# A diffusion backbone step on one core: the second gate's modulation blocks are summed on VectorE inside the up projection, and the input blocks come in another order

## The chip, the core and the metric

The kernel is one inference step of a hybrid diffusion backbone in fp32, written for one core of one Trainium2 chip. The core has TensorE (matmuls into PSUM), VectorE, ScalarE, GpSimd and SyncE, each with an instruction queue of its own, 16 DMA engines, and SBUF as on-chip memory. The queues meet only at semaphores. The metric is the device time in microseconds of one execution; a run is compared by the median of its times.

## The reference, cut to what matters

One layer works on 128 context tokens and 256 latent tokens (384 together), with D = 2048 channels. Both groups have the same weights and another conditioning vector.

```python
def ada_modulation(cvec, w_mod, b_mod):              # w_mod: 2048 x 12288
    m = jax.nn.silu(cvec) @ w_mod + b_mod
    return jnp.split(m[:, None, :], 6, axis=-1)
...
    sh1, sc1, g1, sh2, sc2, g2 = ada_modulation(cvec, lp['w_mod'], lp['b_mod'])
    h = rmsnorm(x, lp['n1']) * (1.0 + sc1) + sh1
    ... = split_columns(h @ lp['w_in'])              # three head groups: attention, convolution, RWKV
    y = jnp.concatenate([y_a, y_b, y_c], axis=-1) @ lp['w_out']
    x = x + g1 * y
    h2 = rmsnorm(x, lp['n2']) * (1.0 + sc2) + sh2
    x = x + g2 * conv_ffn(h2, lp['w_up'], lp['ffn_conv_w'], lp['ffn_conv_b'], lp['w_down'])
```

The modulation `m` has six parts of 2048 columns for two vectors (`c_ctx` and `c`). The first two are needed before the input projection, the third (`g1`) after the output projection, the fourth and fifth before the up projection, and the last (`g2`) only behind the down projection. Then follow an RMSNorm and the outputs.

## The kernel before

Five stages follow each other: the head and the input projection (called the front here), attention and convolution, the RWKV recurrences, the output projection, the feed-forward part (up projection, then down projection).

**Big matmuls.** Weights come from DRAM in pieces of 1 MB into a ring of four slots, all loaded by SyncE in stream order (`load`, L553). A piece is two parts. ScalarE copies each part of an input, output, up or down piece to a rounded format (`hi`, L1413), VectorE takes the difference to the original (`lo`, L1751), and TensorE multiplies three times (high by high, high by low, low by high: `three`, L858 to L860). The split buffers hold four parts (`SPLITS`), so a part's `hi` waits until TensorE has used the part four before. SyncE refills a ring slot when the part's `lo` is done.

**Modulation.** `w_mod` is cut into 12 blocks of 1024 columns. Two ways lead to a block. Ten of them go through the ring: 8 pieces a block, which TensorE reads raw in fp32 (`mod_part`, L890): the two condition vectors are the stationary operand (128 x 2), four column groups of 256 columns go to partitions 0, 32, 64 and 96 of one bank. SyncE refills the slot when TensorE has used it. The other two (`SUMS`, the blocks at places 5 and 8) come by GpSimd's queue, 16 loads of 512 KB a block into three slots; VectorE multiplies each by a column of the condition and adds it up (`mod_step`, L1775, one step per vector), and TensorE only sums the result over the partitions (`mod_sum`, L900). Then ScalarE copies the row out of PSUM (`mod_row`), TensorE turns it into columns (`mod_cols`, L909) and VectorE adds the bias (`mod_col`).

The order of all this is a table, `STREAM`: after the head (42 pieces: blocks 0 to 3 between the first parts of two input blocks), input pieces stand in the order of `IN_BLOCKS` (q, k, v, convolution gates, lora, rkv), and the modulation pieces left over are dealt among them, denser towards the end. `ORDER` is the order in which TensorE takes the parts: modulation pieces are pulled between the two parts of the input piece ahead of them. `STEPS_AT` deals VectorE's sum steps over the parts, `SUM_AT` says ahead of which part TensorE sums, `TAKE` when finished tiles are copied out of PSUM. VectorE also does the 31 taps of the convolution (`conv`, L1888 and L1891); they begin at `glu_end`, behind the last sum step:

```python
glu_end = ACC_END[max(it[0] for it in ITEMS if it[2] == "glu_a")] + LAG_TAKE
glu_end = max(glu_end, max(STEPS_AT) + 1)
```

**Gates.** Behind the front TensorE transposes the columns of both gates (L966), ScalarE copies them (L1492) and GpSimd writes four rows to DRAM (`G_dram`), from where SyncE broadcasts them to all partitions: the first gate for the output projection, the second early in the down projection (`gb2`).

**Up projection.** 22 pairs of blocks of 256 columns (`w` = 0 for u, 1 for the gate values), 8 parts a pair, each part 24 matmuls of 128 x 384. The products of a pair lie in four banks, in two sets that alternate. Per pair ScalarE copies u out, VectorE does a convolution of width 3 (L2235 to L2237), ScalarE the SiLU, VectorE the product (L2245, L2246). VectorE's queue has the splits of a block of four parts ahead of that block's other work. GpSimd has nothing to do there.

## Time and profile before

| | |
|---|---|
| median of 3 runs | 2163.44 us (2159.55 to 2168.05) |
| profiled execution | 2162.47 us, of it 2160.6 us from the first to the last instruction |
| TensorE busy | 2054.3 us (95%) |
| VectorE busy | 1111.2 us (51%) |
| ScalarE busy | 726.6 us (34%) |
| GpSimd busy | 195.2 us (9%) |
| DMA | 342.98 MB, mean 159 GB/s |
| TensorE's granted clock | 0.987 of full speed |

A line of the profile names an engine, an operation and the program's names of what it writes and reads (`out<-in`), with the number of instructions, the mean time of one, the idle time of the engine ahead of it and what ended that. PE is TensorE and PEld its weight loads, DVE VectorE, ACT ScalarE, POOL GpSimd, SP SyncE. An fp32 matmul that isn't split beforehand (the modulation) leaves two records. Matmuls overlap: their durations are modelled, and the distance between two starts is what one costs in a dense stream.

### The profile page before, as it was taken

The numbers are of one execution on the slowest core, as the hardware profiler recorded it, in microseconds if no ns is written. First come the engines' busy times: TensorE is split into PE (matmuls) and PEld (weight loads), VectorE is DVE, ScalarE is ACT, GpSimd is POOL, SyncE is SP. The second block draws the span as 40 slices with busy tenths as digits, with TensorE's granted clock in tenths as the row PEclk, the third lists the DMA queues.
The fourth block names the chain that finished last, engine by engine and source line by source line (L and its number), as shares of the span: only waits on it lengthen the run. The fifth ranks groups of instructions, "written<-read, shape, count | busy, mean of one in ns | idle before, by whom it ended". The sixth has DMA issues, their size and how long they took to land.

```text
span 2160.6 us, 43778 instructions
## 1 busy us (share of the span) xinstructions
PE 2054.3 (95%) x19191; PEld 1815.0 (84%) x19191; DVE 1111.2 (51%) x1875; ACT 726.6 (34%) x1224; POOL 195.2 (9%) x311
## 2 busy tenths in 40 slices
PE   5899999999878888899899999999999999999997
PEld 3579998777667777788899999999999998887886
DVE  2346657765757777534634434434344344445444
ACT  3232222223454444223433333333333333333433
POOL 1000000001235444200000000000000000000001
PEclk9999999999899999999999999999999999999999
DMA  9999878775110100362534343434343446343441
GB/s 367 370 339 325 292 281 294 273 264 187 45 32 9 27 9 14 135 237 78 194 118 136 118 135 119 134 120 134 121 132 123 130 126 246 122 137 100 134 134 61
DMA packets 205101, 342.98 MB, mean 159 GB/s; under 512 B 15037, under 2 KB 138739, under 8 KB 202800
## 3 DMA queue, kind: packets, MB, share of 16 engines
q1 hardware_dynamic: 198912, 318.37, 42.9%
q0 software_dynamic: 6000, 21.83, 2.8%
q8 instruction: 151, 2.47, 0.5%
q14 instruction: 38, 0.31, 0.0%
HBM read 332.62 MB, written 10.31 MB: 159 GB/s over the span
## 4 chain that ended last, share of the span: by engine, by line
PE 88%; DVE 6%; DMA 2%; issue 2%; ACT 1%; POOL 1%; SPq 0%; DVEq 0%; ACTq 0%; POOLq 0%
PE ps L858 25%; PE ps L860 25%; PE ps L859 25%; PE ps L897 3%; DMA ring<-in_w_mod_dram 2%; PE ps L1112 1%; PE ps L1104 1%; PE ps L1106 1%; PE ps L1122 1%; PE ps L1229 1%; PE ps L1171 0%; PE ps L1193 0%; PE ps L1024 0%; PE ps L1162 0%; POOL w_mix L726 0%
## 5 line engine op out<-in xcount | busy, mean ns | idle before, releaser
L1756 DVE TENSOR_TENSOR w_split<-ring,w_split 128x1024 fp32r<-128x1024 f32 x392 | 476.5, 1218 | 644.1 <-ACT w_split L1419 642.0
L1419 ACT ACTIVATE w_split<-ring 128x1024 fp32r<-128x1024 f32 x392 | 409.3, 1052 | 827.9 <-PE ps L860 632.3
L858 PE MATMUL ps<-h_split,w_split 128*128 128x384 f32 x1776 | 596.2, 336 | 0.3 <-DVE h_split L2201 0.3
L860 PE MATMUL ps<-h_split,w_split 128*128 128x384 f32 x1776 | 593.5, 334 | 0.0
L859 PE MATMUL ps<-h_split,w_split 128*128 128x384 f32 x1776 | 593.4, 334 | 0.0
L858 PEld LDWEIGHTS ps<-h_split,w_split 128*128 128x128 f32 x1776 | 333.4, 188 | 9.6 <-issue 7.4
L859 PEld LDWEIGHTS ps<-h_split,w_split 128*128 128x128 f32 x1776 | 333.5, 188 | 0.0
L860 PEld LDWEIGHTS ps<-h_split,w_split 128*128 128x128 f32 x1776 | 333.4, 188 | 0.0
L858 PE MATMUL ps<-w_split,h_split 128*128 128x512 f32 (+1 forms) x528 | 199.9, 379 | 0.8 <-DVE w_split L1756 0.7
L860 PE MATMUL ps<-w_split,h_split 128*128 128x512 f32 (+1 forms) x528 | 195.8, 371 | 0.0
L859 PE MATMUL ps<-w_split,h_split 128*128 128x512 f32 (+1 forms) x528 | 195.8, 371 | 0.0
L858 PE MATMUL ps<-w_split,a_split 128*128 128x512 f32 x348 | 136.7, 393 | 4.1 <-DVE h_f L2264 4.1
L859 PE MATMUL ps<-w_split,a_split 128*128 128x512 f32 x348 | 136.3, 392 | 0.0
L860 PE MATMUL ps<-w_split,a_split 128*128 128x512 f32 x348 | 136.3, 392 | 0.0
L858 PEld LDWEIGHTS ps<-w_split,h_split 128*128 128x128 f32 x528 | 99.7, 189 | 29.2 <-issue 9.7
L860 PEld LDWEIGHTS ps<-w_split,h_split 128*128 128x128 f32 x528 | 99.6, 189 | 17.4
L859 PEld LDWEIGHTS ps<-w_split,h_split 128*128 128x128 f32 x528 | 99.8, 189 | 16.0
L848 POOL TENSOR_TENSOR h_f<-h_f,ring 128x512 f32<-128x512 f32 x4 | 5.1, 1292 | 1108.1 <-DVE ring L2254 1108.0
L897 PE MATMUL ps<-ring,c 128*2 128x256 f32 x1280 | 84.7, 389 | 19.7 <-DMA ring<-in_w_mod_dram 19.6
L2275 DVE TENSOR_TENSOR a_split<-arena,a_split 128x384 fp32r<-128x384 f32 x58 | 32.3, 558 | 102.2 <-ACT a_split L1694 102.2
L858 PEld LDWEIGHTS ps<-w_split,a_split 128*128 128x128 f32 x348 | 65.8, 189 | 18.7 <-DVE h_f L2264 5.3
L1694 ACT ACTIVATE a_split<-arena 128x384 fp32r<-128x384 f32 x58 | 30.3, 525 | 152.2 <-PE ps L860 152.2
(383 smaller groups left out, 2598.1 us busy)
## 6 DMA issues: line engine op xcount, KB each, us to landing
ring<-in_w_up_dram SPq DMA_DIRECT2D x88, 1024.0 KB, 4.9
ring<-in_w_mod_dram SPq DMA_DIRECT2D x48, 1024.0 KB, 7.6
ring<-in_w_in_dram SPq DMA_DIRECT2D x46, 1024.0 KB, 7.4
ring<-in_w_down_dram SPq DMA_DIRECT2D x44, 1024.0 KB, 5.2
ring<-in_w_mod_dram SPq DMA_DIRECT2D x64, 512.0 KB, 7.8
ring<-in_w_out_dram SPq DMA_DIRECT2D x16, 1024.0 KB, 5.6
arena<-in_w_mod_dram POOLq DMA_DIRECT2D x21, 512.0 KB, 6.6
u_buf<-in_w_mod_dram POOLq DMA_DIRECT2D x11, 512.0 KB, 5.1
```

The lines of the kernel that those rows point to most:

```text
L858: mm(o_, lh, rh, start=start, stop=False)
L859: mm(o_, lh, rl, start=False, stop=False)
L860: return mm(o_, ll, rh, start=False, stop=stop)
L897: last = mm(ps[32 * g:32 * g + 2, MOD_BANK[i], 0:BLK], c2_t[:, 2 * q:2 * q + 2], w_raw[:, g, :], start=(q == 0), stop=(q == KT - 1))
L1104: mm(o_, Nm[z][half(c), h, :], blocks(turned, l, 1 - d), start=True, stop=True)
L1106: last = mm(o_, turned, blocks(ident[half(c), half(c)], l, d), start=True, stop=True)
L1112: last = mm(halves(ps[half(c), 4 * z + hp, 32 * i:32 * i + 32], l), XT[z][half(hp), c, 1, HD * i:HD * i + HD], blocks(XT[z][half(hp), c, 0 ...
L1122: last = mm(ps[half(c), 4 * z, toks(h)], TTm[z][half(c), slot(h), :], ZA[z][half(c), h, :, :].rearrange("p a b -> p (a b)"), start=True, s ...
L1419: AC(wh[k % SPLITS][:, 0:width(n)], arrived(n), ACT.Copy).then_inc(s_hi, 1)
L1694: AC(ah[i % 3], act[:, i % FT, :], ACT.Copy).then_inc(s_ah, 1)
L1756: V.tensor_tensor(wl[k % SPLITS][:, 0:w], arrived(n), wh[k % SPLITS][:, 0:w].bitcast(F32), ALU.subtract).then_inc(s_lo, 1)
L2275: V.tensor_tensor(al[i % 3], act[:, i % FT, :], ah[i % 3].bitcast(F32), ALU.subtract).then_inc(s_al, 1)
```

## The change

The modulation has ten blocks instead of twelve in the front; the two that are gone are those of `g2`, the last 2048 columns. `SUMS` are now the blocks at places 5 and 7, and `IN_SEQ` moves the last rkv block (number 18) ahead of the lora blocks. The last sum steps may come closer to their sum, the taps no longer wait for them, and the third load slot of the sums moves from the convolution's buffer to where the lora tiles will be, so ScalarE waits for the last step before it copies those.

The two blocks are computed in the up projection. GpSimd loads `w_mod` for them in 64 pieces of 128 x 512 (256 KB) into three slots, over constants that are not used any more. VectorE has a `gate_step` behind each split, for 32 of every 40 parts: 16 row pieces, two vectors each. Ahead of the pairs 6, 11, 16 and 21 TensorE sums 512 columns over the partitions (`gate_sum`), adds the bias by a matmul with the identity, ScalarE copies four rows of 128 columns for each vector, and GpSimd writes them to DRAM at once. `modcol` gets the bias of the gate from VectorE. Only the first gate is transposed behind the front, and the waits on its rows count two writes instead of four.

```diff
-N_MOD = 6 * D // MOD_W
-MOD_COLS = (0, 1, 2, 3, 6, 4, 7, 8, 5, 9, 10, 11)
-SUMS = (5, 8)
+N_MOD = 5 * D // MOD_W
+MOD_COLS = (0, 1, 2, 3, 6, 4, 7, 5, 8, 9)
+SUMS = (5, 7)
...
+IN_SEQ = (0, 1, 2, 3, 4, 5, 7, 8, 9, 10, 11, 18, 12, 13, 15, 16, 17)
-_in = [("in", j, p) for j in range(len(IN_BLOCKS)) if j not in HEAD for p in range(pieces(j))]
+_in = [("in", j, p) for j in IN_SEQ for p in range(pieces(j))]
...
-SUM_AT = {2 * AT["mod", i + 1, MP // 2 + 1 - k]: i for k, i in enumerate(SUMS)}
+SUM_AT = {2 * AT["mod", i + 1, 1 + 2 * k]: i for k, i in enumerate(SUMS)}
-_ends = [n - lag for n, lag in zip(sorted(SUM_AT), (2 * SPLITS, 2 * SPLITS))]
+_ends = [n - 1 for n in sorted(SUM_AT)]
...
+GATE_W = 512
+GATE_KS = 2 * KT
+GATE_T = 5 * 2 * PARTS
+GATE_SUM_AT = {6 + 5 * k: k for k in range(D // GATE_W)}
...
# SyncE, down projection
+                        sp.wait_ge(s_G, 32 * (1 + D // GATE_W))
# GpSimd, behind the RWKV stage
+            def gate_rows(k):
+                pool.wait_ge(s_mrow, N_MOD + k + 1)
+                for g in range(2):
+                    pool.dma_start(G_dram[1, g, GATE_W * k:GATE_W * (k + 1)].rearrange("(m c) -> m c", c=P), grow2[g:P:32, :]).then_inc(s_G, 16)
+            pool.wait_ge(s_h2, KT)
+            for j in range(D // GATE_W * KT):
+                k, q = j // KT, j % KT
+                if j >= SLOTS:
+                    pool.wait_ge(s_gd, GATE_KS + j - SLOTS + 1)
+                c0 = 5 * D + GATE_W * k
+                pool.dma_start(gslots[:, j % SLOTS, :], a["w_mod"][0][P * q:P * (q + 1), c0:c0 + GATE_W]).then_inc(s_gw[j % SLOTS], 16)
+                if k and q == KT // 2:
+                    gate_rows(k - 1)
+            gate_rows(D // GATE_W - 1)
# TensorE, up projection
+            def gate_sum(i):
+                k = GATE_SUM_AT[i]
+                pe.wait_ge(s_uact, 2 * (i - 1))
+                pe.wait_ge(s_gd, GATE_KS + KT * (k + 1))
+                for b in range(2):
+                    for g in range(MG):
+                        mm(ps[32 * g:32 * g + 2, 4 * (i % 2) + 2, 0:P], stat[:, 47 - b:49 - b], gacc[:, b, toks(g)], start=(b == 0), stop=False)
+                for g in range(MG):
+                    last = mm(ps[32 * g:32 * g + 2, 4 * (i % 2) + 2, 0:P], modcol[:, 5 * KT + MG * k + g, :], ident, start=False, stop=True)
+                last.then_inc(s_gsum, 1)
             for i in range(DFF // BLK):
+                if i in GATE_SUM_AT:
+                    gate_sum(i)
                 for w in range(2):
+                    if w == 1 and i in GATE_SUM_AT:
+                        pe.wait_ge(s_mrow, N_MOD + GATE_SUM_AT[i] + 1)
# ScalarE: ahead of the copies of a lora tile; up projection
+                        ac.wait_ge(s_gd, 2 * KT)
...
+                if b % 2 == 0 and b // 2 in GATE_SUM_AT:
+                    k = GATE_SUM_AT[b // 2]
+                    ac.wait_ge(s_gsum, len(SUMS) + k + 1)
+                    if k:
+                        ac.wait_ge(s_G, 32 * (1 + k))
+                    AC(grow2, ps[:, 4 * (b // 2 % 2) + 2, 0:P], ACT.Copy).then_inc(s_mrow, 1)
# VectorE
-            glu_end = max(glu_end, max(STEPS_AT) + 1)
...
+            def gate_step(s):
+                j, b = s // 2, s % 2
+                k, q = j // KT, j % KT
+                z = j % SLOTS
+                dv.wait_ge(s_gw[z], 16 * (len(range(z, GATE_KS, SLOTS)) + j // SLOTS + 1))
+                c_col = c2_t[:, 2 * q + b:2 * q + b + 1]
+                if q == 0:
+                    if k:
+                        dv.wait_ge(s_gsum, len(SUMS) + k)
+                    last = V.tensor_scalar(gacc[:, b, :], gslots[:, z, :], c_col, None, ALU.mult)
+                else:
+                    dv.wait_ge(s_d, summed[b])
+                    last = V.scalar_tensor_tensor(gacc[:, b, :], gslots[:, z, :], c_col, gacc[:, b, :], ALU.mult, ALU.add)
...
                         lo(P_UP + PARTS * b + p)
+                        t = PARTS * (b - 2) + p
+                        if 0 <= t < GATE_T * len(GATE_SUM_AT) and 6 <= t % GATE_T < 6 + 2 * KT:
+                            gate_step(2 * KT * (t // GATE_T) + t % GATE_T - 6)
```

What the tables make of this is seen in the order of the instructions. TensorE in the front, at a convolution gate block: the kernel before (L858 to L860 are input matmuls, L897 modulation pieces of 8 matmuls each).

```order
L859 MATMUL ps<-h_split,w_split 128x384
L860 MATMUL ps<-h_split,w_split 128x384
L897 MATMUL ps<-ring,c2 2x256 x16
L858 MATMUL ps<-h_split,w_split 128x384
L859 MATMUL ps<-h_split,w_split 128x384
```

TensorE at such a block in the changed kernel (L886 to L888 input matmuls, L925 modulation).

```order
L887 MATMUL ps<-h_split,w_split 128x384
L888 MATMUL ps<-h_split,w_split 128x384
L925 MATMUL ps<-ring,c2 2x256 x8
L886 MATMUL ps<-h_split,w_split 128x384
L887 MATMUL ps<-h_split,w_split 128x384
```

Two pieces in one place have become one. Over the whole front behind the head there are 46 pieces in 37 places before (28 single, 9 double) and 30 pieces in 30 places after.

VectorE in the front, at the last sum steps and the first taps: the kernel before (L1787 sum step, L1756 split, L1888 first tap, L1891 tap, L1825 columns of a modulation block).

```order
L1787 SCALAR_TENSOR_TENSOR arena<-arena,c2 128x1024
L1756 TENSOR_TENSOR w_split<-ring,w_split 128x512
L1787 SCALAR_TENSOR_TENSOR arena<-u_buf,c2,arena 128x1024
L1825 TENSOR_TENSOR modcol<-ps,vcol 128x16
L1787 SCALAR_TENSOR_TENSOR arena<-u_buf,c2,arena 128x1024
L1888 TENSOR_SCALAR u_buf<-arena,vcol 128x399
L1756 TENSOR_TENSOR w_split<-ring,w_split 128x512
L1888 TENSOR_SCALAR u_buf<-arena,vcol 128x399 x2
L1756 TENSOR_TENSOR w_split<-ring,w_split 128x512
L1888 TENSOR_SCALAR u_buf<-arena,vcol 128x399
L1891 SCALAR_TENSOR_TENSOR u_buf<-arena,vcol,u_buf 128x399 x7
L1756 TENSOR_TENSOR w_split<-ring,w_split 128x1024
```

VectorE at the first taps in the changed kernel (L1835 sum step, L1804 split, L1936 first tap, L1939 tap).

```order
L1835 SCALAR_TENSOR_TENSOR arena<-arena,c2 128x1024
L1936 TENSOR_SCALAR u_buf<-arena,vcol 128x399
L1835 SCALAR_TENSOR_TENSOR arena<-arena,c2 128x1024
L1936 TENSOR_SCALAR u_buf<-arena,vcol 128x399 x2
L1835 SCALAR_TENSOR_TENSOR arena<-arena,c2 128x1024
L1936 TENSOR_SCALAR u_buf<-arena,vcol 128x399
L1939 SCALAR_TENSOR_TENSOR u_buf<-arena,vcol,u_buf 128x399
L1804 TENSOR_TENSOR w_split<-ring,w_split 128x1024
L1835 SCALAR_TENSOR_TENSOR arena<-arena,c2 128x1024
L1939 SCALAR_TENSOR_TENSOR u_buf<-arena,vcol,u_buf 128x399 x2
L1804 TENSOR_TENSOR w_split<-ring,w_split 128x1024
L1835 SCALAR_TENSOR_TENSOR arena<-arena,c2 128x1024
```

Before, the first tap stands behind the last sum step; after, taps and the last 12 sum steps alternate, from the last split of block 18 to that of block 13 (12 sum steps, 4 first taps, 22 taps and 8 splits, four of these 512 wide).

VectorE in the up projection: the kernel before (L1756 split, L2235 to L2237 convolution, L2245 and L2246 product).

```order
L2235 TENSOR_SCALAR u_buf<-u_buf,vcol 128x385
L2236 SCALAR_TENSOR_TENSOR u_buf<-u_buf,vcol 128x385
L2237 SCALAR_TENSOR_TENSOR u_buf<-u_buf,vcol 128x385
L1756 TENSOR_TENSOR w_split<-ring,w_split 128x1024 x4
L2245 TENSOR_TENSOR arena<-ps,u_buf 128x128
L2246 TENSOR_TENSOR arena<-ps,u_buf 128x256
L2245 TENSOR_TENSOR arena<-ps,u_buf 128x128
```

VectorE at the same place in the changed kernel (L1804 split, L2280 gate step, L2305 to L2307 convolution, L2315 product).

```order
L2305 TENSOR_SCALAR u_buf<-u_buf,vcol 128x385
L2306 SCALAR_TENSOR_TENSOR u_buf<-u_buf,vcol 128x385
L2307 SCALAR_TENSOR_TENSOR u_buf<-u_buf,vcol 128x385
L1804 TENSOR_TENSOR w_split<-ring,w_split 128x1024
L2280 SCALAR_TENSOR_TENSOR consts<-consts,c2 128x512
L1804 TENSOR_TENSOR w_split<-ring,w_split 128x1024
L2280 SCALAR_TENSOR_TENSOR consts<-consts,c2 128x512
L1804 TENSOR_TENSOR w_split<-ring,w_split 128x1024
L2280 SCALAR_TENSOR_TENSOR consts<-consts,c2 128x512
L1804 TENSOR_TENSOR w_split<-ring,w_split 128x1024
L2280 SCALAR_TENSOR_TENSOR consts<-consts,c2 128x512
L2315 TENSOR_TENSOR arena<-ps,u_buf 128x128
```

Behind each of a block's four splits a gate step has come in. TensorE ahead of pair 6 in the changed kernel (L1372 the sum, L1374 the bias, the rest input matmuls of the up projection):

```order
L887 MATMUL ps<-h_split,w_split 128x384
L888 MATMUL ps<-h_split,w_split 128x384
L1372 MATMUL ps<-consts,stat 2x128 x8
L1374 MATMUL ps<-consts,modcol 2x128 x4
L886 MATMUL ps<-h_split,w_split 128x384
L887 MATMUL ps<-h_split,w_split 128x384
```

Twelve matmuls of 2 x 128 now stand between two pairs; before, the next pair followed at once.

## Rows read from the trace of the kernel before

**Rows 1.** The page, head line: the span.
```profile
span 2160.6 us, 43778 instructions
```
**Rows 2.** Busy time by stretch: us, each engine's busy us (instructions), clock, DMA, GB/s.
```profile
0.00:126.00 126.00, 95.98 (x813) 58.39 (x813) 38.99 (x100) 40.20 (x69) 7.40 (x17) 0.99 0.99 374
126.00:525.00 399.00, 398.93 (x2715) 339.09 (x2708) 251.93 (x315) 97.59 (x117) 20.91 (x35) 1.00 0.78 278
...
1035.00:1766.00 731.00, 730.25 (x4236) 730.12 (x4237) 316.59 (x420) 233.13 (x335) 0.00 (x0) 1.00 0.40 131
```
**Rows 3.** Chain of waits, 100 to 135 us: start, us, what.
```profile
119.07 7.24 DMA ring<-in_w_mod_dram
126.35 1.04 PE ps L897 x16
```
**Rows 4.** Timeline of ScalarE in the up projection: start, us, line, releaser.
```profile
1107.01 1.06 ACT L1419 ACTIVATE w_split<-ring 128x1024 fp32r<-128x1024 f32 x1 [3.10 <-PE ps L860]
1111.17 1.06 ACT L1419 ACTIVATE w_split<-ring 128x1024 fp32r<-128x1024 f32 x1 [3.10 <-PE ps L860]
```
**Rows 5.** Timeline of TensorE around one modulation piece.
```profile
164.47 0.34 PE L860 MATMUL ps<-h_split,w_split 128*128 128x384 f32 x1
164.74 1.04 PE L897 MATMUL ps<-ring,c 128*2 128x256 f32 x16
...
166.00 0.34 PE L859 MATMUL ps<-h_split,w_split 128*128 128x384 f32 x1
```
**Rows 6.** Timeline of TensorE around two modulation pieces in one place.
```profile
381.14 0.34 PE L860 MATMUL ps<-h_split,w_split 128*128 128x384 f32 x1
381.41 1.91 PE L897 MATMUL ps<-ring,c 128*2 128x256 f32 x32
...
383.53 0.34 PE L859 MATMUL ps<-h_split,w_split 128*128 128x384 f32 x1
```
**Rows 7.** Chain of waits, 415 to 425 us: a block's row turned into columns.
```profile
420.48 0.54 PE ps L912 x4
```
**Rows 8.** Chain of waits, 523 to 530 us: the end of the front.
```profile
525.20 0.13 PE ps L860
...
526.29 0.29 ACT arena L1429
...
527.60 0.38 PE ps L966 x2
```
**Rows 9.** Groups by line and shape, 0 to 540 us: busy us, mean ns, idle before.
```profile
L1891 DVE SCALAR_TENSOR_TENSOR u_buf<-arena,vcol,u_buf 128x399 f32<-128x399 f32 x120 | 67.9, 629 | 0.0
L1787 DVE SCALAR_TENSOR_TENSOR arena<-arena,c 128x1024 f32<-128x1024 f32 x40 | 50.6, 1279 | 1.3 <-DVE arena L1787 1.1 <-DVE arena L1784 0.2
L1460 ACT ACTIVATE arena<-ps 128x512 f32<-128x512 f32 x12 | 6.3, 596 | 21.0 <-PE ps L860 21.0
L1888 DVE TENSOR_SCALAR u_buf<-arena,vcol 128x399 f32<-128x399 f32 x4 | 1.9, 485 | 0.1
L1784 DVE TENSOR_SCALAR arena<-arena,c 128x1024 f32<-128x1024 f32 x2 | 1.5, 750 | 5.0 <-DMA arena<-in_w_mod_dram 5.0
```
**Rows 10.** SyncE's waits, 130 to 530 us: us in total, times, longest.
```profile
SPq L563 <- PE ps L897: 284.2, 43, 9.6
```
**Rows 11.** Groups by line and shape, 1060 to 1740 us.
```profile
L1756 DVE TENSOR_TENSOR w_split<-ring,w_split 128x1024 fp32r<-128x1024 f32 x165 | 201.7, 1224 | 381.0 <-ACT w_split L1419 381.0
L1419 ACT ACTIVATE w_split<-ring 128x1024 fp32r<-128x1024 f32 x166 | 175.7, 1060 | 465.6 <-PE ps L860 465.6
```
**Rows 12.** GpSimd's modulation loads (line 745): least, median, most; ns to issue, us to land.
```profile
L745 POOL DMA_DIRECT2D arena<-in_w_mod_dram x21: 556/584/765, 151.8 to 351.1; - x21
...
DMA to landing us min/median/max: 3.8/6.1/13.3
```
**Rows 13.** Chain of waits, 26 to 33 us: transposes of 128 columns in the head.
```profile
27.26 1.93 PE ps L887 x16
```

More of the change, by code:

```diff
@@ L423, in build @@
         rdiag, _ = carve(consts, C_M4, 3, P)
+        gacc, o = carve(consts, C_M4, 2, GATE_W)
+        gslots, o = carve(consts, o, SLOTS, GATE_W)
+        assert o <= C_END
+        grow2, o = carve(arena, FT * TOK + 2 * TOK, P)
+        assert o <= NA
         ytmp, _ = carve(ubuf, 0, 2, OUT_W)
@@ L776, in _ @@
             pool.wait_ge(s_grow, 1)
-            for i in range(2):
-                for g in range(2):
-                    pool.dma_start(G_dram[i, g].rearrange("(k p) -> k p", p=P), grow[g:2 * KT:2, i, :]).then_inc(s_G, 16)
+            for g in range(2):
+                pool.dma_start(G_dram[0, g].rearrange("(k p) -> k p", p=P), grow[g:2 * KT:2, 0, :]).then_inc(s_G, 16)
             root(kss)
             pool.wait_ge(s_pvc, len(ATT) // 2)
-            pool.wait_ge(s_G, 64)
+            pool.wait_ge(s_G, 32)
             pool.wait_ge(s_out, 32)
@@ L843, in _ @@
             root(stat[:, 28:31])
+            def gate_rows(k):
+                pool.wait_ge(s_mrow, N_MOD + k + 1)
+                for g in range(2):
+                    pool.dma_start(G_dram[1, g, GATE_W * k:GATE_W * (k + 1)].rearrange("(m c) -> m c", c=P), grow2[g:P:32, :]).then_inc(s_G, 16)
[9 more added lines that the diff above has]
+            gate_rows(D // GATE_W - 1)
             for t in range(2):
@@ L964, in _ @@
             pe.wait_ge(s_mcol, N_MOD)
-            for i, c0 in enumerate((2 * KT, 5 * KT)):
-                last = tr(ps[0:2 * KT, 4, toks(i)], modcol[:, c0:c0 + KT, :].rearrange("p k g -> p (k g)"), ident)
-            last.then_inc(s_gT, 1)
+            tr(ps[0:2 * KT, 4, toks(0)], modcol[:, 2 * KT:3 * KT, :].rearrange("p k g -> p (k g)"), ident).then_inc(s_gT, 1)
             pe.wait_ge(s_const, 32)
@@ L1548, in _ @@
             ac.wait_ge(s_expb, 2)
[L1549 removed]
+            ac.wait_ge(s_G, 32)
             ac.wait_ge(s_out, 32)
@@ L2015, in _ @@
             dv.wait_ge(s_cc, 2)
-            dv.wait_ge(s_G, 64)
+            dv.wait_ge(s_G, 32)
             dv.wait_ge(s_out, 32)
@@ L2218, in _ @@
             W3 = TOK + 1
+            def gate_step(s):
[11 more added lines that the diff above has]
+                    last = V.scalar_tensor_tensor(gacc[:, b, :], gslots[:, z, :], c_col, gacc[:, b, :], ALU.mult, ALU.add)
+                summed[b] = mark(last)
+                if b == 1:
+                    dv.wait_ge(s_d, summed[b])
+                    dv.sem_inc(s_gd, 1)
             for b in range(2 * (DFF // BLK) + 1):
```

12 lines of the change are left out of this document (6 added, 6 removed).

## The prediction

> **What bounds the kernel now.** I began with the span [rows 1] and a table by stage [rows 2]. Up to 126 us the DMA engines are 99% busy and TensorE 76%: this head waits for weights. From 126 to 525 us TensorE is busy 398.93 of 399 us while the DMA share is 0.78, VectorE 63% and ScalarE 24%. In the up projection (1035 to 1766 us) TensorE is busy 730 of 731 us, VectorE 43%, DMA 40%. The chain of waits [rows 3] gives the border: its last wait for a weight transfer ends at 126.3 us; after it the chain is only TensorE until the last input block ends at 525.3 us. So the change takes work from one TensorE-bound stretch and puts a smaller amount into another, and both are worth their TensorE time as long as VectorE and the transfers keep up.
>
> A busy share alone would not do, since matmul ends are modelled. So I read starts. In the up projection a part of 24 matmuls is handed on every 4.16 us (two ScalarE splits at 1107.01 and 1111.17, each released by TensorE) [rows 4]: 0.173 us per matmul of 384 columns. The front has the same step, so what lies between two input matmuls beyond 0.173 us is the price of what was put between.
>
> **What the change removes from the front.** Two modulation blocks of 8 pieces, 16 ring loads of 1 MB, and their matmuls (16 records, that is 8 matmuls, a piece). A single piece: the last input matmul before it starts at 164.47, the second one behind it at 166.00; 1.53 less two steps of 0.173 is 1.18 us [rows 5]. Two pieces in one place: 381.14 to 383.53, 2.39 less 0.35 is 2.04 us [rows 6]. So the second piece costs 0.87 us (16 records at 0.054 us) and the change of matmul kind 0.31 us. By the order lists, TensorE behind the head has 46 pieces in 37 places before (28 single, 9 double) and 30 pieces in 30 places after. Before: 28 x 1.18 + 9 x 2.04 = 51.4 us; after: 30 x 1.18 = 35.4 us; 16.0 us go. Each block also turns its row into columns, 0.54 us in the chain [rows 7]; seven of these stand among the input blocks before and five after: 1.1 us.
>
> The end of the front changes too. Before, the last matmul runs until 525.3 us, ScalarE copies three tiles of 256 columns and then the modulation row (end 526.6), TensorE turns it, and the gate transposition starts at 527.60 [rows 8]: 2.3 us. After, the last input block is 512 wide, so three copies of 0.596 us [rows 9], 1.8 us, but the row is copied ahead of them and its turn lies beside them: about 0.4 us less. Front together: 16.0 + 1.1 + 0.4 = 17.5 us less.
>
> Does something else become late there? SyncE's loads waited 284 us in total for mod matmuls to free their ring slots [rows 10]; with 16 fewer pieces the ring holds more input pieces and less must be moved per us, so the DMA share falls. VectorE's work is the same in a shorter time, and in another order: convolution taps now start before the last sum steps. The worst stretch runs from the split of block 18's last part to that of the last part of block 13: 12 sum steps (1.279 us), 22 taps (0.629), 4 first taps (0.485) [rows 9] and 8 splits, four of them half as wide but all counted at 1.224 us [rows 11]: 15.3 + 13.8 + 1.9 + 9.8 = 40.9 us. TensorE needs from the end of block 18 to the start of that last part 4 x 4.16 + 3 x 2.08 + 3 x 1.18 + 0.87 = 27.3 us. VectorE starts with a lead: a part's ScalarE split can begin three parts before TensorE needs it, 12.5 us, less 1.06 and 1.22 us for the two splits [rows 11], plus block 18's last part itself, 4.2 us: 14.4 us. 14.4 + 27.3 - 40.9 leaves 0.8 us, some 3 us if half-wide splits take half. I take no wait here; without the lead it would be up to 13.6 us. ScalarE's copies of the lora block now wait for the last sum step, which lies ahead of that block's last splits on VectorE, so nothing else can be queued behind a wait that never ends.
>
> **What it adds in the up projection.** VectorE: 120 steps of 128x512 and 8 first ones. By interpolation between 399 and 1024 columns [rows 9] a step takes 0.629 + 113 x 0.00104 = 0.75 us, a first one 0.53: 94 us on an engine that is idle 414 of 731 us [rows 2]. Each stands behind one split; a split is late only after 12.5 - 1.06 - 1.22 = 10.2 us, and the most that stands ahead of it now is four steps, 3 us, in a block of 16.6 us. Cost nothing; the cover is VectorE's idle time.
>
> GpSimd: 64 loads of 256 KB into three slots and 8 row writes, with nothing behind them in its queue until the end of the kernel. Its 32 front loads of 512 KB took 0.58 us to issue and 3.8, 6.1 and 13.3 us (least, median, most) to land [rows 12]. A slot is refilled when its two steps are done and is needed two loads later, 4 parts or 16.6 us; 6.7 us fits. Two row writes and half a transposition leave the attention stage, below 0.2 us.
>
> ScalarE: four copies of 128x128 in an engine that is idle 68%. Each waits for its sum; behind it stand the next SiLUs and splits, but the split ahead of it is itself released by the end of the part that the sum follows, so it waits about a us. SyncE: the second gate's load now waits for all rows; the last sum is 8 parts (33 us) ahead of the down projection and that load stands eight pieces into it. Cost nothing.
>
> TensorE: four sums, each 8 matmuls of 2x128 and 4 for the bias, 24 records. It waits for products of two blocks ago, done long before, for steps that ended two parts earlier, and four parts later for ScalarE's copy, so no wait; but its own time is on the path. The trace has no such matmul of 128 columns. From below: the same form at 256 columns takes 0.054 us a record, half of it for half the columns, 24 x 0.027 + 0.31 = 0.96 us. From above: a fixed price per record, 24 x 0.054 + 0.31 = 1.6 us; further off, the 128-column transposes of the head, which use the whole array, 1.93 us for 16 [rows 13]: 24 x 0.121 + 0.31 = 3.2 us. The four column groups make 0.054 us of a pass that lasts four times that, so it is bound by columns, and I take 1.1 us near the lower end: 4.4 us in all (3.8 to 6.4, at most 12.8).
>
> On this last term "TensorE: Matmul & The Clock Gate" of the Trainium skill, section "Back-to-back issue gap", speaks against the change: a stream of weight load and matmul pairs at 128 columns is said to sustain about 81 ns each. By that rule a sum would take 24 x 0.081 + 0.31 = 2.25 us, the four 9.0 us, and the kernel would come to about 2155 us. The trace has this form at 256 columns below that figure, 54 ns, so I give the rule only part of the first rival's chance.
>
> **Sum.** 2162.47 us (the profiled execution) - 17.5 + 4.4 = 2149.4 us. The median of the three runs, 2163.44 us, lies 1.0 us above the profiled execution, so against it the forecast is 2150.4 us, 0.6% less.
>
> **Rivals.** (1) The sums in the up projection don't overlap their column groups and each record costs like a head transpose: + 8.4 us, 2158.8 us. For it: no row shows 128 columns in this form. Against: 0.054 us at 256 columns. 8%.
> (2) VectorE's overlap of taps and sum steps holds the splits of blocks 12 and 13 or 15. The margin worked out is 0.8 us against a lead of 14.4; with half the lead TensorE waits 6.4 us, 2156.8 us; with none 13.6 us, 2164.0 us. For it: VectorE is the fuller engine there. Against: the half-wide splits, and weights that come earlier than before. 10%.
> (3) The change doesn't shorten the front: were transfers its limit, the input pieces would come no sooner and the end would stay: 2163.4 + 4.4 = 2168 us. Against it: no TensorE wait on a transfer behind 126 us and a DMA share of 0.78. 4%.
> (4) Slower: GpSimd's loads starve VectorE, whose splits stand behind its steps. Three slots turn once in landing + 0.58 + two splits and two steps (3.9 us); TensorE's pace gives three loads 24.9 us. So it decides from a landing time of 20.4 us; each further us costs 64/3 = 21 us, and the gain of 13.1 us is gone at 21.0 us. At 22 us the time is 2150.4 + 34 = 2184 us. For it: landings up to 13.3 us in the busy front. Against: the up projection moved 131 GB/s against 278 there [rows 2]. 7%.
>
> **How the numbers follow.** My forecast has 68%; 3% stay for a larger gain from the front. Its own range, with 3.8 to 6.4 us for the sums and 1 us on the front, is 2148.8 to 2153.4 us. Two in ten left out and some run-to-run spread give 2146 to 2160 us, which takes in rivals 1 and most of 2. No change means within 0.5%, 10.8 us, about what a measurement can tell: the border is 2152.6 us. Of my forecast's 68% some 53 lie below it; with the larger gain, faster has 0.56. Rivals 1, 2, 3 and the rest of the forecast make 0.37 the same; rival 4 is slower, 0.07.
>
> **What would show it.** The last input matmul should end near 508 us, with mod pieces all single and no TensorE wait in the hundred us before; a wait there on VectorE's split is rival 2. In the up projection the stretch from its first to its last part should be 4 to 6 us longer, four groups of 24 records, each moving the next input matmul by about 1.1 us; 2 us or more is rival 1. VectorE's busy time there should rise by some 94 us with no TensorE wait on its splits; waits of VectorE on the gate's slots that last several us are rival 4. The forecast is wrong if the front shrinks by less than 14 us or the up projection grows by more than 8 us.

## The result, and the profile after

The changed kernel took 2150.32 us (median of 7 runs, 2145.59 to 2154.36), the kernel before 2164.50 us (7 runs, 2158.19 to 2168.62). The ratio is 0.9937, with a 95% interval of 0.9918 to 0.9956: 14.2 us less by the medians and 0.6% by the ratio, against a forecast of 2150.4 us. The profiled execution of the changed kernel took 2150.32 us; its span answers to [rows 1]:

```profile
span 2148.5 us, 43819 instructions
```

Busy time by stretch of the changed kernel, in the columns of [rows 2] (us, then PE, PEld, DVE, ACT, POOL busy, granted clock, DMA share, GB/s):

```profile
0.00:126.00 126.00, 98.22 (x809) 59.27 (x813) 38.85 (x99) 39.97 (x69) 7.40 (x17) 0.97 0.99 374
126.00:507.90 381.90, 381.87 (x2459) 332.60 (x2447) 252.97 (x314) 98.54 (x117) 21.00 (x35) 1.00 0.70 247
...
1018.00:1749.00 731.00, 729.62 (x4304) 727.69 (x4305) 400.71 (x547) 232.57 (x334) 40.50 (x73) 1.00 0.46 154
```

The stretches kept their kind. The head still waits for transfers at 374 GB/s. The input blocks still have TensorE busy without a gap at full clock, but now end at 507.9 instead of 525.3 us, and their DMA share fell from 0.78 to 0.70. In the up projection VectorE rose by 84 us in windows of equal length (400.71 against 316.59 in [rows 2]) and TensorE is busy throughout as before.

The chain of waits of the changed kernel (start, us, what) shows the same border as [rows 3] and the new end of the front that answers to [rows 8]:

```profile
111.14 7.92 DMA ring<-in_w_mod_dram
...
126.51 1.05 PE ps L925 x16
...
507.69 0.24 PE ps L888
...
507.95 1.58 ACT arena L1501 x3
...
509.58 0.28 PE ps L993
509.87 0.42 PE ps L1047 x4
```

The chain's last wait for a weight transfer ends at 119 us, and the front's last matmul ends at 507.93. The three copies by ScalarE and their follow-up take 1.94 us until the attention's first scores at 509.87; before, the same step took 2.6 us, from 525.3 to 527.9.

TensorE's timeline in the changed kernel (start, us, line, shapes), first around one modulation piece as in [rows 5], then around the first of the four new sums in the up projection:

```profile
164.59 0.34 PE L888 MATMUL ps<-h_split,w_split 128*128 128x384 f32 x1
164.86 1.04 PE L925 MATMUL ps<-ring,c 128*2 128x256 f32 x16
...
166.12 0.34 PE L887 MATMUL ps<-h_split,w_split 128*128 128x384 f32 x1
...
1231.89 0.34 PE L888 MATMUL ps<-h_split,w_split 128*128 128x384 f32 x1
1232.16 0.62 PE L1372 MATMUL ps<-consts,stat 128*2 128x128 f32 x16
1232.60 0.40 PE L1374 MATMUL ps<-consts,modcol 128*2 128x128 f32 x8
...
1233.21 0.34 PE L887 MATMUL ps<-h_split,w_split 128*128 128x384 f32 x1
```

A piece costs 166.12 - 164.59 - 0.35 = 1.18 us, as before. A sum costs 1233.21 - 1231.89 - 0.35 = 0.97 us: 24 records at 0.027 us (the first 16 take 0.44 us from start to start) and 0.31 us for the change of matmul kind. The other three, at 1399.3, 1566.7 and 1734.1 us, cost the same.

The waits in the changed kernel's up projection, 1040 to 1740 us (us in total, times, longest):

```profile
POOL consts L868 <- DVEq L2284: 602.2, 61, 41.8
ACT w_split L1460 <- PE ps L888: 476.9, 165, 3.4
DVE w_split L1804 <- ACT w_split L1460: 299.6, 144, 2.9
...
PEld ps L1372 <- issue: 1.0, 4, 0.2
```

GpSimd waits for VectorE to free slots, and VectorE's splits wait for ScalarE, which waits for TensorE: everything hangs on TensorE, as before. VectorE never waits for a load, and TensorE never for a split. The new groups on VectorE there, 1060 to 1740 us (busy us, mean ns, idle before), and, from the view of their line, the new loads (ns to issue, first and last start us) and their landing:

```profile
L2280 DVE SCALAR_TENSOR_TENSOR consts<-consts,c 128x512 f32<-128x512 f32 x120 | 89.5, 746 | 0.0
...
L2277 DVE TENSOR_SCALAR consts<-consts,c 128x512 f32<-128x512 f32 x8 | 3.8, 480 | 0.0
```
```profile
L868 POOL DMA_DIRECT2D consts<-in_w_mod_dram x64: 548/548/675, 1047.4 to 1687.9; - x64
...
DMA to landing us min/median/max: 3.0/4.5/6.2
```

### The profile page after: what moved, and what is told of

Its sections match the earlier page's. It is cut to its first block, busy times and chain, and to the rows that moved or that the text cites. A ratio compares the mean times of both kernels' runs of the same rounds, so it can differ in the third digit from the quotient of the medians.

```text
span 2148.5 us, 43819 instructions
## 1 busy us (share of the span) xinstructions
PE 2048.8 (95%) x19022; PEld 1816.7 (85%) x19022; DVE 1198.1 (56%) x2002; ACT 729.5 (34%) x1226; POOL 234.8 (11%) x381
## 3 DMA queue, kind: packets, MB, share of 16 engines
q1 hardware_dynamic: 194560, 301.59, 41.2%
## 4 chain that ended last, share of the span: by engine, by line
PE 87%; DVE 6%; DMA 3%; issue 2%; POOL 1%; ACT 1%; SPq 1%; DVEq 0%; ACTq 0%; POOLq 0%
PE ps L886 25%; PE ps L888 25%; PE ps L887 24%; DMA ring<-in_w_mod_dram 2%; PE ps L925 2%; PE ps L1138 1%; PE ps L1130 1%; PE ps L1132 1%; PE ps L1148 1%; PE ps L1255 1%; SPq L578 1%; POOL w_mix L739 0%; PE ps L1356 0%; PE ps L1219 0%; PE ps L1064 0%
## 5 line engine op out<-in xcount | busy, mean ns | idle before, releaser
L1804 DVE TENSOR_TENSOR w_split<-ring,w_split 128x1024 fp32r<-128x1024 f32 (+1 forms) x392 | 476.9, 1219 | 539.4 <-ACT w_split L1460 538.0
L1460 ACT ACTIVATE w_split<-ring 128x1024 fp32r<-128x1024 f32 (+1 forms) x392 | 412.1, 1054 | 840.9 <-PE ps L888 763.5
L886 PE MATMUL ps<-h_split,w_split 128*128 128x384 f32 x1776 | 595.9, 336 | 0.0
L888 PE MATMUL ps<-h_split,w_split 128*128 128x384 f32 x1776 | 593.4, 334 | 0.0
L886 PEld LDWEIGHTS ps<-h_split,w_split 128*128 128x128 f32 x1776 | 333.4, 188 | 7.5 <-issue 6.6
L888 PEld LDWEIGHTS ps<-h_split,w_split 128*128 128x128 f32 x1776 | 333.4, 188 | 0.0
L886 PE MATMUL ps<-w_split,h_split 128*128 128x512 f32 (+1 forms) x528 | 200.1, 379 | 0.8 <-DVE w_split L1804 0.7
L888 PE MATMUL ps<-w_split,h_split 128*128 128x512 f32 (+1 forms) x528 | 196.1, 371 | 0.0
L886 PE MATMUL ps<-w_split,a_split 128*128 128x512 f32 x348 | 136.7, 393 | 4.1 <-DVE h_f L2334 4.1
L888 PE MATMUL ps<-w_split,a_split 128*128 128x512 f32 x348 | 136.3, 392 | 0.0
L886 PEld LDWEIGHTS ps<-w_split,h_split 128*128 128x128 f32 x528 | 99.8, 189 | 29.0 <-issue 11.4
L888 PEld LDWEIGHTS ps<-w_split,h_split 128*128 128x128 f32 x528 | 99.9, 189 | 17.5
L868 POOL DMA_DIRECT2D consts<-in_w_mod_dram x64 | 35.4, 553 | 631.1 <-DVEq L2284 602.2
L2280 DVE SCALAR_TENSOR_TENSOR consts<-consts,c 128x512 f32<-128x512 f32 x120 | 89.5, 746 | 0.0
L925 PE MATMUL ps<-ring,c 128*2 128x256 f32 x1024 | 70.9, 400 | 17.1 <-DMA ring<-in_w_mod_dram 17.1
```

Source lines behind the costliest of these rows:

```text
L868: pool.dma_start(gslots[:, j % SLOTS, :], a["w_mod"][0][P * q:P * (q + 1), c0:c0 + GATE_W]).then_inc(s_gw[j % SLOTS], 16)
L886: mm(o_, lh, rh, start=start, stop=False)
L888: return mm(o_, ll, rh, start=False, stop=stop)
L925: last = mm(ps[32 * g:32 * g + 2, MOD_BANK[i], 0:BLK], c2_t[:, 2 * q:2 * q + 2], w_raw[:, g, :], start=(q == 0), stop=(q == KT - 1))
L1460: AC(wh[k % SPLITS][:, 0:width(n)], arrived(n), ACT.Copy).then_inc(s_hi, 1)
L1804: V.tensor_tensor(wl[k % SPLITS][:, 0:w], arrived(n), wh[k % SPLITS][:, 0:w].bitcast(F32), ALU.subtract).then_inc(s_lo, 1)
```

## The experiments

Each profiled execution can be cut at three places that all kernels have: the first scores of the attention (L1047 in the changed kernel), the first turn of h2 (L1356) and the first residual of the down projection (L2334). The table gathers their first starts for all kernels that ran; the sections below refer to it. The first dealt modulation piece behind the head starts between 164.0 and 167.0 us, later where the head took longer; the column "from piece to scores" counts from there and so leaves the head out. All in us.

| kernel | span | to the scores | from piece to scores | scores to h2 | h2 to residual | to the end |
|---|---|---|---|---|---|---|
| before | 2160.6 | 527.9 | 363.2 | 507.6 | 926.4 | 198.7 |
| changed | 2148.5 | 509.8 | 344.9 | 509.6 | 930.3 | 198.8 |
| changed, again | 2142.8 | 509.5 | 344.9 | 504.8 | 930.4 | 198.1 |
| no gate work | 2140.6 | 510.3 | 344.9 | 505.3 | 926.4 | 198.6 |
| front of before | 2171.9 | 528.9 | 363.2 | 513.8 | 930.4 | 198.8 |
| matmuls back | 2160.0 | 525.4 | 358.8 | 508.1 | 930.4 | 196.1 |
| loads kept | 2150.6 | 514.7 | 350.7 | 510.7 | 926.4 | 198.8 |
| taps behind | 2150.7 | 510.0 | 344.9 | 511.5 | 930.4 | 198.8 |
| steps twice | 2149.8 | 509.9 | 344.9 | 511.9 | 930.4 | 197.6 |
| one slot | 2145.4 | 508.9 | 344.9 | 507.6 | 931.1 | 197.8 |
| pairs | 2142.2 | 507.0 | 339.9 | 508.8 | 930.3 | 196.1 |
| pairs, again | 2144.2 | 505.3 | 339.9 | 510.9 | 930.4 | 197.6 |
| fours | 2166.8 | 524.9 | 360.2 | 512.9 | 930.4 | 198.6 |

My theory was the prediction's: the front is bound by TensorE and gets shorter by the matmuls taken out of it, the four sums cost 4 us, and everything else is hidden. The first four kernels separate the two terms (kernel before, beside them: 2165.57 us, 23 runs).

**No gate work: what the up projection pays.**
```
-GATE_SUM_AT = {6 + 5 * k: k for k in range(D // GATE_W)}
+GATE_SUM_AT = {}
...
-            for j in range(D // GATE_W * KT):
+            for j in range(0):
...
-            gate_rows(D // GATE_W - 1)
```


> The changed kernel without the work that was added to the up projection: no loads by GpSimd, no gate steps, no sums, no row writes. The second gate is not computed; the first gate's rows are read in its place. Theory (all of the added cost is TensorE's time in the four sums, 0.97 us each by the trace): 3.9 us less than the changed kernel, 2150.3 - 3.9 = 2146.4 us, ratio to the kernel before 0.992. Rival (VectorE's 94 us or the 64 loads cost something that no wait shows): clearly more than that, from 8 us less, below 2142 us, and input matmuls that follow each other faster than one per 0.173 us.

Measured: 2143.44 us (2142.42 to 2148.08), ratio 0.9905 [0.9892, 0.9917]. That is 6.9 us under the changed kernel, more than the 3.9 us expected. The profiles tell where it lies. The first turns of h2 and the first residuals, as first and last start (each line: min/median/max ns, then us), in the kernel without gate work:

```profile
L1354 PE MATMUL ps<-consts,arena x64: 272/275/551, 1015.6 to 1039.5; 128*128 128x128 f32 x64
```
```profile
L2332 DVE TENSOR_TENSOR h_f<-h_f,u_buf x12: 424/424/424, 1942.0 to 1952.1; 128x256 f32<-128x256 f32 x12
```

and in the changed kernel:

```profile
L1356 PE MATMUL ps<-consts,arena x64: 272/275/550, 1019.4 to 1043.3; 128*128 128x128 f32 x64
```
```profile
L2334 DVE TENSOR_TENSOR h_f<-h_f,u_buf x12: 424/424/426, 1949.7 to 1959.8; 128x256 f32<-128x256 f32 x12
```

926.4 us against 930.3: the whole of the gate's work in the up projection costs 3.9 us, which is four sums at 0.97. In the table this stage has 926.4 us in all three kernels without sums and 930.3 to 931.1 us in all ten with them. The two profiled spans differ by 7.9 us; of the rest, 4.3 us lie between the scores and h2, where none of the edits is, and the changed kernel run again had 504.8 us there. I take it for spread from run to run; the end of this section comes back to it.

**Front of before, gate work in the up projection: the front alone.**
```
-N_MOD = 5 * D // MOD_W
+N_MOD = 6 * D // MOD_W
...
-IN_SEQ = (0, 1, 2, 3, 4, 5, 7, 8, 9, 10, 11, 18, 12, 13, 15, 16, 17)
+IN_SEQ = (0, 1, 2, 3, 4, 5, 7, 8, 9, 10, 11, 12, 13, 15, 16, 17, 18)
...
+            glu_end = max(glu_end, max(STEPS_AT) + 1)
```


> The added work in the up projection alone: the front has the tables of the kernel before again (twelve blocks, 46 pieces in 37 places behind the head, old order of input blocks, taps behind the last sum step), so the second gate is computed twice. Theory: the kernel before and 3.9 us, 2164.5 + 3.9 = 2168.4 us, ratio 1.002, and the last input matmul of the front ends near 525 us again. Rival (the gain came from what else the up projection or the rows changed): less than 2162 us.

Measured: 2169.47 us (2165.82 to 2173.67), ratio 1.0019 [1.0010, 1.0029]: 3.9 us over the kernel before, as expected. The front has its 363.2 us as before, the up projection its 930.4 us: the sums alone make the kernel slower, and the whole gain is the front's.

**Matmuls back, loads left out: is it the matmuls or the transfers?**
```
                     last = mm(ps[32 * g:32 * g + 2, MOD_BANK[i], 0:BLK], c2_t[...], w_raw[:, g, :], ...)
+                if i >= N_EARLY and n % 2 == 0 and p > 1 and extra[0] < 16:
+                    extra[0] += 1
+                    for r in range(2):
+                        for g in range(MG):
+                            last = mm(... same operands ..., start=False, stop=False)
```


> The changed kernel with TensorE's work put back into the front and no load put back: in 16 modulation pieces the first part's four matmuls are done three times instead of once, 16 more records a piece, as many as the 16 pieces that the change took away (the modulation comes out wrong by that). Theory (the front's gain is TensorE's time): 16 x 0.87 = 13.9 us more than the changed kernel, 2164.2 us, ratio 1.000. Rival (the gain is 16 MB less through the ring, slots that come free sooner): no change, 2150 us, ratio 0.994.

Measured: 2162.03 us (2158.66 to 2165.55), ratio 0.9989 [0.9979, 1.0000], 11.7 us back of the 13.9 expected. In the profile the scores start 15.6 us later; 1.7 us of that are the head's, and from the first dealt piece on the front takes 13.8 us more (358.8 against 344.9), the forecast to 0.1 us. The ring brings some 17 MB less, as in the changed kernel (301.59 against 318.37 MB): in the profile that is worth nothing.

**Loads kept, matmuls cut to a few small ones: the other half of the pair.**
```
-                for g in range(MG):
+                for g in range(MG if i < N_MOD - 2 else 1):
+                    w = BLK if i < N_MOD - 2 else 8
...
```


> The kernel before with all its loads, but of the two blocks of the second gate TensorE multiplies only 8 of 1024 columns (4 records a piece instead of 16, one of four column groups; the second gate comes out wrong). Theory: 12 records a piece go, 16 x 12 x 0.054 = 10.4 us, and the four left are shorter, up to 16 x 0.11 = 1.8 us more: 2152.3 to 2154.1 us, ratio 0.995. Rival (transfers and ring slots): no change, 2164.5 us, ratio 1.000.

Measured: 2151.68 us (2149.34 to 2152.50), ratio 0.9934 [0.9922, 0.9946]: 13.9 us gone with every load of the kernel before in place, more than the 10.4 to 12.2 us expected. In the profile the scores start 13.2 us earlier, and from the first dealt piece on the front takes 12.5 us less (350.7 against 363.2); the places stay, with their price for the change of kind, and there are no sums to pay for. Together the two kernels show that TensorE's time bounds the front behind 126 us, and that the prediction's third rival (transfers) is out.

The next four take away a cover, or carry the finding further (kernel before, beside them: 2164.01 us, 11 runs).

**Taps behind the sum steps: the edit of VectorE's order.**
```
+            glu_end = max(glu_end, max(STEPS_AT) + 1)
```


> The changed kernel, with the taps of the convolution held back until VectorE's last gate step, as they were in the kernel before (there the steps of GLU ended first); the results are the same. It tests the edit of the taps' start by itself. Theory: taps and splits have room left behind the last gate step (124 taps at 0.63 us are 78 us and the 24 splits of w_split 29 us, in the last 109 us or so of the stage), TensorE stays without a wait, and the time is the changed kernel's: 2150.3 us, ratio 0.994 to the kernel before. Rival: the taps no longer fit, the last of them end behind the up projection or push splits, and the time is 5 to 15 us more, ratio 0.996 to 1.001, with idle time of TensorE before a matmul of the last 100 us that ends on VectorE.

The expectation names the wrong place: the steps that held the taps back in the kernel before are VectorE's sum steps in the front, and the 109 us are the front's last ones, not the up projection's. Measured: 2148.79 us (2145.17 to 2152.55), ratio 0.9925 [0.9909, 0.9941]. The 120 taps now start from 386.5 instead of 352.8 us, the last of them at 495.5 against 494.3 us, and the scores at 510.0 us. From the first dealt piece to the scores both kernels take 344.9 us: the order in which taps and sum steps overlap gains nothing, and it costs nothing either. In neither profile does a matmul of the front behind 130 us wait for a split, so the prediction's second rival is out.

**Every sum step twice: VectorE's room in the up projection.**
```
                     summed[b] = mark(V.scalar_tensor_tensor(gacc[:, b, :], ...))
+                    summed[b] = mark(V.scalar_tensor_tensor(gacc[:, b, :], ...))
+                    dv.wait_ge(s_d, summed[b])
```


> The changed kernel with every sum step of VectorE made twice (the second gate comes out doubled in its modulation part). VectorE has some 90 us more in the up projection: about 490 of its 731 us busy. Theory: VectorE's work lies beside TensorE's and has room, so the time stays: 2150.3 us, ratio 0.994, and the up projection (first turn of h2 to first residual) stays at 930 us. Rival: VectorE is close to its end where steps, taps and splits of w_split meet; then TensorE waits for splits and the time is 5 to 30 us more, ratio 0.996 to 1.007.

Measured: 2148.43 us (2146.54 to 2151.61), ratio 0.9926 [0.9913, 0.9939]. The up projection by stretch (columns as above):

```profile
1021.80:1751.80 730.00, 729.67 (x4306) 727.57 (x4307) 489.34 (x665) 232.28 (x334) 39.99 (x72) 1.00 0.45 154
```

VectorE has 489 us of 730 instead of 401, and TensorE shows none of it.

**One slot for the gate's loads: the slower rival made likely.**
```
-                if j >= SLOTS:
-                    pool.wait_ge(s_gd, GATE_KS + j - SLOTS + 1)
+                if j >= 1:
+                    pool.wait_ge(s_gd, GATE_KS + j)
...
-                z = j % SLOTS
+                z = 0
```


> The changed kernel with one slot instead of three for GpSimd's loads of the gate's weights: a load can start only when the step before it has freed the slot, so VectorE meets the landing of each (3.0, 4.5 and 6.2 us from issue: shortest, median, longest). The results are the same. It tests the slower rival of the prediction, in which VectorE waits for loads and delays splits behind it. Theory: a load's turn of some 4.5 + 0.6 us and the two steps and one split that lie ahead of the next step come to 7.8 us, under the 8.3 us or so that TensorE takes for the stretch, so TensorE stays without waits: 2150 to 2153 us, ratio 0.994 to 0.995, with VectorE's waits of 1 to 4 us at most of the 64 steps showing. Rival (the prediction's formula with two splits): 9.0 against 8.3 us, 64 x 0.65 = 42 us more: 2192 us, ratio 1.013, TensorE waiting for splits.

Measured: 2150.40 us (2147.20 to 2155.68), ratio 0.9941 [0.9925, 0.9956]. The waits of this kernel's up projection now have a line of VectorE for the loads:

```profile
DVE w_split L1804 <- ACT w_split L1460: 219.5, 135, 2.9
DVE consts L2280 <- DMA consts<-in_w_mod_dram: 77.9, 52, 4.0
```

VectorE meets 52 landings and waits 77.9 us in all, 1.5 us on the mean and 4.0 at most. Its waits for ScalarE fell by 80 us (299.6 to 219.5): it waits for a load where it would have waited for TensorE. The prediction's formula with two splits (42 us) was too gloomy. The 0.7 us that this stage takes longer in the table (931.1 against 930.4) are not the slot's: they arise in the first 12 us behind the first turn of h2 (the 21st matmul of the up projection starts 11.8 us behind it instead of 11.1, the 401st 83.0 instead of 82.3), and the first of the loads is issued 28.7 us behind it.

**Modulation pieces in pairs: the price of a place.** In the front each of the 30 pieces stood in a place of its own, and each place has its 0.31 us.
```
-    return int(len(_left) * (i / len(_in)) ** 1.3)
+    return min((int(len(_left) * (i / len(_in)) ** 1.3) + 1) // 2 * 2, len(_left))
```


> The changed kernel with the pieces of the modulation that are dealt out over the input's blocks taken in twos: 15 double places in the front instead of 30 single ones. The results are the same. Theory (a place costs 0.31 us for itself beside its 32 records at 0.027): 15 x 0.31 = 4.6 us less, 2145.7 us, ratio 0.9915, the front's last matmul near 503.3 us. Rival 1 (a piece costs 1.18 us wherever it lies): no change, 2150.3 us, 0.994. Rival 2: two pieces in a row (2.05 us) come too late or hold the ring's slots longer, TensorE waits for transfers in the front, and the time is some us more, ratio over 0.995.

Measured: 2144.74 us (2139.28 to 2148.13), ratio 0.9905 [0.9890, 0.9920], 5.6 us under the changed kernel. The idle time of TensorE's weight loads ahead of the modulation matmuls from 130 to 510 us (us, times; the matmuls themselves run on without a gap), first in the changed kernel, then with pairs:

```profile
L925 PE MATMUL ps<-ring,c x480: 377/379/381, 164.9 to 503.2; 128*2 128x256 f32 x160
...
  issue: 6.9, 23
```
```profile
L925 PE MATMUL ps<-ring,c x480: 377/379/379, 167.0 to 492.2; 128*2 128x256 f32 x160
...
  issue: 3.9, 13
```

The same 480 records, ten gaps fewer, 3.0 us less: 0.30 us a gap. The scores start 2.8 us earlier, against 4.6 forecast for the front: in this execution the head had brought less by 126 us (366 GB/s against 374), which delays the front's start of its own. From the first dealt piece on (164.9 and 167.0 us) the front takes 5.0 us less, 0.33 us for each of the 15 places gone. (The 0.027 us a record in this expectation and in the next is the figure for 128 columns; these records have 256 and take 0.054 us. The forecast of 15 x 0.31 us doesn't hang on it.)

**Fours, and pairs and the changed kernel once more** (kernel before, beside them: 2164.14 us, 17 runs).
```
-    return int(len(_left) * (i / len(_in)) ** 1.3)
+    return min((int(len(_left) * (i / len(_in)) ** 1.3) + 3) // 4 * 4, len(_left))
```


> The changed kernel with the dealt-out modulation pieces taken in fours: 8 places in the front instead of 30 (or 15 with pairs). The results are the same. Theory (0.31 us a place, the records at 0.027 us wherever they lie): 22 x 0.31 = 6.8 us less than the changed kernel, 2143.5 us, ratio 0.990, and some 2 us less than with pairs; in the stretch from 130 us to the front's end TensorE's idle time before modulation records falls from 6.9 us (singles) and 3.9 us (pairs) to about 2 us. Rival: four pieces of the ring in a row make the input's blocks behind them late; TensorE waits for transfers or splits after 130 us, and the time is that of the pairs or more, ratio over 0.991.

Measured: 2165.24 us (2158.96 to 2171.13), ratio 0.9999 [0.9987, 1.0011]. My theory failed and its rival holds: the whole gain is gone. The chain of waits of this kernel, and its waits from 130 to 525 us:

```profile
164.77 1.02 PE ps L925 x16
165.81 8.59 DMA ring<-in_w_in_dram
174.42 1.06 ACT w_split L1460
175.51 1.24 DVE w_split L1804
...
177.48 0.32 PE ps L887
...
241.74 1.88 PE ps L925 x32
243.64 8.43 DMA ring<-in_w_in_dram
```
```profile
ACT w_split L1460 <- DMA ring<-in_w_in_dram: 73.1, 16, 19.5
PEld ps L886 <- DVE w_split L1804: 11.8, 6, 4.5
```

With singles ScalarE's splits waited 29.8 us for input weights in that stretch (longest 6.1), with pairs 49.5 us (longest 9.1), with fours 73.1 us (longest 19.5), and then TensorE itself waits, its weight loads 11.8 us for splits. Its gaps ahead of modulation matmuls did not fall either (5.4 us, 19 times): the lagging input matmuls of earlier parts go between the four, and TensorE meets them in 15 places of two, as with pairs. By the waits the matmuls stand still for 13.8 us, 8.7 for splits and 5.1 for a block's columns, whose addition stands behind a late split on VectorE. Behind the waits the granted clock falls, which it did not do with pairs in these stretches; the kernel with fours, in the columns of [rows 2]:

```profile
126.00:190.00 64.00, 59.99 (x367) 53.45 (x360) 38.99 (x40) 17.96 (x22) 8.33 (x14) 0.95 0.90 324
...
250.00:300.00 50.00, 45.45 (x333) 41.50 (x334) 24.43 (x24) 10.98 (x14) 3.05 (x5) 0.93 0.60 202
```

From 176.8 to 181.7 and from 254.6 to 260.2 us input matmuls follow each other at 0.32 us instead of 0.17; by these starts I estimate the price of the slow clock at another 5 us. Rounding up also deals the pieces up to 3 MB earlier, when the transfers are still 90% busy; how much of the loss is this and how much the four in a row was not tried.

> The kernel with pairs once more, beside the changed kernel on one chip. Theory: 3 to 5 us under it, ratio to the kernel before 0.9905 to 0.992. Rival: no difference that holds, within 1 us of the changed kernel.

Measured: 2143.96 us (2142.48 to 2147.60), ratio 0.9905 [0.9890, 0.9919], 4.7 us under the changed kernel on the same chip, as theory said. The intervals of the two ratios still overlap, but both sets agree on 0.9905, and from the first dealt piece to the scores both profiles with pairs take 339.9 us against 344.9 in all six with single pieces: in the front the gain of 5 us is shown. It is the best version that ran.

> The changed kernel itself, as the common measure of this set. Theory: 2150.3 us, ratio 0.9937, as before; and from the first turn of h2 to the first residual 930.3 us as in its first profile, while the stretch from the first scores to the first turn of h2 differs by some us from execution to execution with the granted clock (505.3 to 513.8 us in the profiles so far). Rival: the changed kernel stands nearer 2147 us, and part of the distance to the kernel without the gate's work was the spread of the runs.

Measured: 2148.64 us (2144.65 to 2156.20), ratio 0.9928 [0.9910, 0.9946]. The up projection has its 930.4 us, and the stretch from the scores to h2 504.8 us, below the 505.3 to 513.8 us named. So the changed kernel itself covers the values of the kernel without gate work. The RWKV part of that stretch, up to the first turn of h2 (columns as above; the number before the last two is the granted clock), without gate work and then with pairs, again:

```profile
585.90:1015.60 429.70, 385.76 (x9301) 328.44 (x9301) 267.96 (x655) 171.73 (x367) 135.91 (x213) 0.98 0.21 71
```
```profile
578.30:1016.20 437.90, 393.46 (x9301) 336.02 (x9301) 268.22 (x655) 171.81 (x367) 136.04 (x213) 0.95 0.21 70
```

The same 9301 matmuls take 429.7 us at a mean clock of 0.98 and 437.9 us at 0.95; TensorE's busy time differs by 7.7 of those 8.2 us. The changed kernel had 434.4 us at 0.96 in its first profile, the kernel before 433.0 us at 0.98, so the clock does not account for all of it. The attention ahead of it varies as well, from 72.6 to 78.0 us over all profiles. What makes the clock fall for longer in one execution than in another stays open, and whether any of these edits has a part in it as well; one profile of each kernel can't tell.

## Why the prediction held, step by step

- **The bound of the front.** Right, and shown from both sides: matmuls without loads bring 13.8 us back, loads without most of the matmuls leave 12.5 us gone. The front's last matmul ended at 507.93 us against "near 508", 17.4 us earlier.
- **The front's term, 17.5 us.** Measured 18.1 to the first scores, and 18.2 from the first dealt piece to them (363.2 in both kernels with the old front, 344.9 in all six with the new one). Pieces and column turns gave the 17.4 us up to the last matmul (17.1 in the sum), the end of the front 0.7 us instead of 0.4. All pieces behind the head are single; the 24 that stand alone between two input matmuls cost 1.06 to 1.28 us, 1.18 in the median.
- **The sums, 4.4 us.** Right, a little high: 3.9 us, 0.97 each, at the lower end of the bounds. A record of 128 columns takes half of one of 256, so this form is bound by its columns. The column groups do overlap: the records of the four groups start within 0.02 us of each other, and the next four 0.108 us behind the first (0.215 us with 256 columns), so rival 1 is out. The rule from "TensorE: Matmul & The Clock Gate" of the Trainium skill ("Back-to-back issue gap", 81 ns a pair at 128 columns) does not agree with the trace for this form: 27 ns a record, and 0.97 instead of 2.25 us a sum.
- **What was costed at nothing.** VectorE's 93 us (89.5 + 3.8; worked out as 94) stayed beside TensorE, and twice as much would too. (Its busy time rose by 84 only, since neighbouring instructions overlap at their ends and the stretch counts that once.) The loads landed after 3.0, 4.5 and 6.2 us, far from the 20.4 us at which the slower rival decides; with a third of the slots they still cost nothing.
- **VectorE's overlap of taps and sum steps.** The margin of 0.8 us was a lower bound: TensorE stayed busy for 381.87 of 381.9 us, and the order with the taps behind took the same 344.9 us from the first dealt piece on.
- **What the sum left out.** 18.1 - 3.9 = 14.2 us equals the timed difference, yet the two profiled spans differ by 12.1 only. The 2.0 us between are in the stretch from scores to h2, most of them in its RWKV part with the clock of 0.96 against 0.98. So the forecast of 2150.4 us was 1 us too cautious in its terms (13.1 against 14.2), and that it met the median to 0.1 us owes something to the spread: run again, the changed kernel had 2148.64 us.

## To carry to other kernels

Find the stretch in which one engine is busy without a gap, and price work moved out of it and into it by the starts of its neighbours there; 17 MB of traffic or 90 us of another engine weighed nothing while that held. A change of matmul kind between two streams has a price per place, so small work is dealt out in twos rather than in ones, until the transfers behind it come late: pairs won 5 us and fours lost 17. And before a difference of a few us is explained, look which stage holds it, and count from the same instruction in both kernels: from the first dealt piece to the scores one front repeated to 0.1 us here, and the up projection too (but for 0.7 us ahead of the edit with one slot), while the head moved by 3 us and the stretch from the scores to h2 by 9 us, in part with the clock.

## What the runs showed of the hardware

- Four column groups of two columns each, streams of 128 columns: 0.027 us a record, half of the 0.054 us at 256 columns; the records of the four groups start within 0.02 us of each other.
- The RWKV stage, with the same 9300 or so small matmuls, took 429.7 us at a mean granted clock of 0.98 and up to 437.9 us at 0.95; two profiles of the changed kernel itself differ by 2.2 us there (434.4 and 432.2).
- In the kernel with fours TensorE stood still from 172.8 and 249.5 us on, for 4.0 and 5.1 us, and the granted clock was then at half of full speed until 181.7 and 260.2 us: 0.32 us an input matmul instead of 0.17.
- GpSimd's loads landed after 4.5 us (median, 256 KB) in the up projection at 154 GB/s, against 6.1 us (512 KB) in the front at 278 GB/s [rows 2, 12]. Size and traffic differ at once, so what each of them does is not shown.
